# The first phase of a gated decoder layer, rebuilt as slots of one token tile

**Trace summary.** One profiled execution on the slowest core, in us unless ns is written; L12 is line 12 of the kernel. 1 busy time (PEld: TensorE's weight loads), 2 busy tenths in 40 slices (PEclk: granted clock), 3 DMA queues, 4 the chain that ended last, 5 costly groups with the idle time before them and its releaser, 6 DMA issues.

```text
span 1401.2 us, 20991 instructions; the slowest of 8 cores (1394.0 to 1401.2 us)
## 1 busy us (share of the span) xinstructions
PE 1247.0 (89%) x7944; PEld 699.3 (50%) x7944; DVE 633.1 (45%) x934; ACT 430.2 (31%) x716; POOL 80.5 (6%) x95
## 2 busy tenths in 40 slices
PE   1366999799999969999999888999999979999994
PEld 0242333444555636555555444555558854444783
DVE  0391566433056622299838596222226452122334
ACT  1371666300331336345820240111133032111003
POOL 1000000000020000011200000000000000000000
PEclk9957999855999989999999999999999999999997
DMA  8976000670057997510336622444244394543753
GB/s 185 217 151 104 1 1 3 134 117 1 1 100 175 223 214 161 127 31 13 50 95 117 139 58 38 74 77 69 31 65 62 46 206 88 80 60 46 87 65 121
DMA packets 116328, 127.12 MB, mean 91 GB/s; under 512 B 35782, under 2 KB 96838, under 8 KB 116199
## 3 DMA queue, kind: packets, MB, share of 16 engines
q0 software_dynamic: 70640, 67.64, 34.0%
q1 hardware_dynamic: 45591, 58.14, 14.0%
HBM read 171.20 MB, written 23.65 MB: 139 GB/s over the span
## 4 chain that ended last, share of the span: by engine, by line
PE 73%; DMA 9%; DVE 8%; issue 5%; ACT 3%; SPq 1%; DVEq 0%; POOL 0%; ACTq 0%; POOLq 0%
PE ps L344 21%; PE ps L627 11%; PE ps L621 11%; PE ps L651 9%; PE ps L439 4%; PE ps L455 4%; DMA ADA<-w_ada 3%; DMA qd<-Q 2%; PE ps L479 2%; PE ps L480 2%; PE ps L598 2%; ACT sqj L816 1%; PE ps L401 1%; DMA WS<-w_s 1%; PE ps L518 1%
## 5 line engine op out<-in xcount | busy, mean ns | idle before, releaser
L344 PE MATMUL ps<-hT,WH 128*128 128x512 bf16 (+1 forms) x1280 | 243.1, 349 | 0.3 <-ACT U L667 0.3
L621 PE MATMUL ps<-h2T,W 128*128 128x512 bf16 (+1 forms) x880 | 182.2, 350 | 7.1 <-DVE X L1132 4.2
L627 PE MATMUL ps<-h2T,W 128*128 128x512 bf16 (+1 forms) x880 | 181.4, 349 | 3.7 <-DVE X L1132 3.7
L1111 DVE TENSOR_TENSOR ACTB<-ps,SG 128x512 bf16<-128x512 f32 (+1 forms) x110 | 67.2, 611 | 251.6 <-PE ps L627 246.0
L344 PEld LDWEIGHTS ps<-hT,WH 128*128 128x128 bf16 x1280 | 114.8, 98 | 117.5 <-issue 3.9
L651 PE MATMUL ps<-W,ACTB 128*128 128x256 bf16 x1496 | 165.3, 273 | 3.5 <-DVE X L1132 1.6
L651 PEld LDWEIGHTS ps<-W,ACTB 128*128 128x128 bf16 x1496 | 146.1, 98 | 21.4 <-issue 4.7
L808 ACT ACTIVATE SG<-ps 128x512 f32<-128x512 f32 (+1 forms) x110 | 58.5, 533 | 256.6 <-PE ps L621 256.6
L621 PEld LDWEIGHTS ps<-h2T,W 128*128 128x128 bf16 x880 | 79.8, 98 | 92.3 <-issue 11.4
L627 PEld LDWEIGHTS ps<-h2T,W 128*128 128x128 bf16 x880 | 79.9, 98 | 88.9 <-issue 7.2
L455 PE MATMUL ps<-hT,W 128*128 128x512 bf16 (+1 forms) x320 | 64.1, 355 | 4.7 <-ACT U L713 4.7
(11 more groups left out here) (174 smaller groups left out, 1454.9 us busy)
## 6 DMA issues: line engine op xcount, KB each, us to landing
W<-w_ffn_in POOLq DMA_DIRECT2D x20, 1024.0 KB, 14.8
ADA<-w_ada POOLq DMA_DIRECT2D x6, 2048.0 KB, 28.9
W<-w_ffn_out POOLq DMA_DIRECT2D x8, 1408.0 KB, 13.2
xin<-xc SPq DMA_DIRECT2D x17, 512.0 KB, 13.1
X<-xp SPq DMA_DIRECT2D x17, 512.0 KB, 10.4
y<-X SPq DMA_DIRECT2D x17, 512.0 KB, 2.9
WH<-w_in POOLq DMA_DIRECT2D x8, 1024.0 KB, 10.2
xd<-GP SPq DMA_DIRECT2D x8, 712.0 KB, 7.1
```

Of the source, the lines that this page charges most:

```text
L344: m = pe.matmul(bank(b)[:, 0:w], lhsT=wh[:, k, (j % 4) * 128:(j % 4 + 1) * 128], rhs=src(k, s), start=k == 0, stop=k == KC - 1)
L621: m = pe.matmul(bank(bg)[:, 0:w], lhsT=wv[:, k, jj * 128:(jj + 1) * 128], rhs=h2T[:, k, l0:l0 + w], start=k == 0, stop=k == KC - 1)
L627: m = pe.matmul(bank(bu)[:, 0:w], lhsT=wv[:, k, 512 + jj * 128:512 + (jj + 1) * 128], rhs=h2T[:, k, l0:l0 + w], start=k == 0, stop=k == KC ...
L1111: dve.tensor_tensor(out=ACTB[:, j, l0:l0 + w], in0=bank(bu)[:, 0:w], in1=SG[n % 2][:, 0:w], op=ALU.mult).then_inc(*up("actb", g, j, li))
```

**Timings so far.**

| what | value |
|---|---|
| time, median of 3 runs | 1404.91 us (1401.9 to 1405.68) |
| profiled execution: time, span | 1402.2 us, 1401.2 us |
| TensorE busy (matmul) | 1247.0 us, 89% |
| VectorE, ScalarE, GpSimd busy | 633.1, 430.2, 80.5 us |
| VectorE, statistics of v, 128x512, twice a tile | 0.69 and 0.68 us each |
| VectorE, mixing product 128x512, twice a tile | 0.69 us each |
| DMA of `ADA` blocks 0 and 1 on the chain of waits | 4.34 to 51.7 us |
| first matmul of v | 122.7 us |
| first matmul of the mixing | 277.85 us |

**Task.**

```python
mod = silu(c) @ w_ada + b_ada
sh1, sc1, gt1, sh2, sc2, gt2 = split(mod, 6)
h = rmsnorm(x, g_norm1) * (1 + sc1) + sh1
proj = h @ w_in + b_in                 # [u | v | ga | gb | gate A | gate B], 1024 columns each
u, v = split(gelu(z), 2)
v = layernorm(v, ln_v_g, ln_v_b)
a = u * (tril(W_s[g]) @ v + b_s[g])    # within chunks of 128 tokens, 4 groups of features
# ... conv branch, merge, output projection, second norm, SwiGLU feed-forward, final norm
```

**Change tried.** The stages from the first norm to the mixing become 18 slots. In slot i TensorE does the v matmuls of tile i, the transposes of tile i+3, two blocks of u of an earlier group of four tiles, and the mixing of tile i-6; five mixing tiles are left for the gb stage, which also takes three blocks of the modulation instead of two. The modulation of a prompt tile is eight operations of 128x128 with a scale and a shift per feature. The inverse roots are taken on GpSimd as powers, not on ScalarE as square roots. Each pair of one-row bias matmuls becomes one matmul with 128 rows that are zero but for two. The weights of the first two modulation blocks come in four parts, and those of v and u are asked for behind them at once. Two buffers take the place of three for `BT` and `VR`, three of two for `Q`, six of eight for `XIN`.

```diff
+    SLOTS = []
+    for i in range(NTT + 1):
+        us = []
+        if 2 <= i:
+            sq, q = (i - 2) // 4, (i - 2) % 4
+            us = [(sq, 2 * q), (sq, 2 * q + 1)]
+        if i == NTT:
+            us += [(4, j) for j in range(KC)]
+        SLOTS.append((i if i < NTT else None, us, [i - 6] if i >= 6 else []))
+    MIXTAIL = {1: 12, 3: 13, 5: 14, 7: 15, 9: 16}
...
+        def first_norm(tt):
+            p = tt + 1 if tt < 3 else 2
+            pe.wait_ge(*at("n1_xn", tt))
+            claim(2 * p, 2 * p + 1)
+            for c in range(KC):
+                m = pe.transpose(chunks(p)[:, c, :], XN[tt % 2][:, c * 128:(c + 1) * 128], ident32)
+            m.then_inc(*up("n1_tp", tt))
+            freed[2 * p] = freed[2 * p + 1] = ("hT", tt)
+
+        def mix(tt):
+            pe.wait_ge(*at("nB", tt))
+            for jg in range(2):
+                b = 6 + jg
+                claim(b)
+                pb = bank(b).rearrange("p (j t) -> p j t", j=4)
+                gi = 0 if tt < 16 else 1
+                bs = bsHL[:, gi, :].rearrange("p (g t) -> p g t", g=4)[:, 2 * jg:2 * jg + 2, :]
+                pe.matmul(pb.rearrange("p (g d) t -> p g d t", d=2), lhsT=onesz,
+                          rhs=bs.unsqueeze(2).to_broadcast([128, 2, 2, 128]), start=True, stop=False)
+                for jj in range(4):
+                    j = jg * 4 + jj
+                    m = pe.matmul(pb[:, jj, :], lhsT=nB[:, tt, j * 128:(j + 1) * 128],
+                                  rhs=(WT if tt < 16 else WTS)[:, j // 2, :], start=False, stop=jj == 3)
+                m.then_inc(*up("mix_mm", tt, jg))
+                freed[b] = ("mixed", tt, jg)
...
+        for i, us, ms in SLOTS:
+            if i is not None:
...
                 for h in range(2):
...
+                    claim(2 + h)
+                    out = bank(2 + h)
...
+                    pe.matmul(out, lhsT=onesz, rhs=bvHL[:, h * 512:(h + 1) * 512], start=True, stop=False)
                     for k in range(KC):
...
+                        m = pe.matmul(out, lhsT=hT[:, k, i * 128:(i + 1) * 128], rhs=WH[h][:, k, :], start=False, stop=k == KC - 1)
                 m.then_inc(*up("v_mm", i))
...
+                freed[2] = freed[3] = ("v_gelu", i)
+                if i + 3 < NTT:
+                    first_norm(i + 3)
...
+            for m_ in ms:
...
+                mix(m_)
         ada(2)
...
+            if x in MIXTAIL:
...
+                mix(MIXTAIL[x])
+            if x in (11, 18, 25):
+                ada(3 + (x - 11) // 7)
...
+        def first_norm(tt):
+            pt = chunks(tt + 1 if tt < 3 else 2)
+            dve.wait_ge(*at("n1_tp", tt))
+            if tt < 16:
+                for c in range(KC):
+                    o = dve.tensor_scalar(out=hT[:, c, tt * 128:(tt + 1) * 128], in0=pt[:, c, :],
+                                          scalar1=modT[:, M_G1 * 8 + c, 16:17], scalar2=modT[:, M_SH1 * 8 + c, 16:17],
+                                          op0=ALU.mult, op1=ALU.add)
+                o.then_inc(*up("hT", tt))
+                return
...
+        for i, us, ms in SLOTS:
+            if i is not None and i >= 2:
+                v_norm(i - 2)
+            if i is not None and i + 3 < NTT:
+                first_norm(i + 3)
...
+            for m in ms:
+                mixed(m)
...
+        for q in range(4):
+            pool.dma_start(out=ADB[q], in_=wa3[:, :, q * 512:(q + 1) * 512]).then_inc(*up(f"d_adb{q}", by=16))
+        for h in range(2):
+            pool.dma_start(out=WH[h], in_=wi3[:, :, 1024 + h * 512:1536 + h * 512]).then_inc(*up(f"d_h{h}", "v", by=16))
+        pool.dma_start(out=wview(1, KC, 1024), in_=wi3[:, :, 0:1024]).then_inc(*up("d_w1", "u", by=16))
```

More of the change, by code:

```diff
@@ L26 @@
 NST = len(ST512)
-NXIN = 8
+NXIN = 6
 NA = 178
@@ L163, in program @@
     SA = sb("SA", [128, KC, T], BF16, OFF_B)
+    ADB = [sb(f"ADB{i}", [128, KC, 512], BF16, OFF_B + i * 8192) for i in range(4)]
     ADA = [sb(f"ADA{i}", [128, KC, 1024], BF16, OFF_D + i * 16384) for i in range(2)]
[L165 to L169, removed]
     VEC = sb("VEC", [NVEC, D], F32, OFF_S)
     CC = sb("CC", [17, D], F32, OFF_S + 4096)
-    WS32 = sb("WS32", [128, 4, 128], F32, OFF_S + 12288)
-    WTf = sb("WTf", [128, 4, 128], F32, OFF_S + 14336)
+    LVG = sb("LVG", [128, D], F32, OFF_S)
+    LVB = sb("LVB", [128, D], F32, OFF_S + 4096)
+    XN = [sb(f"xn{i}", [128, D], F32, OFF_S + 8192 + i * 4096) for i in range(2)]
     A8 = sb("A8", [8, 4, 8], F32, OFF_S + 16384)
@@ L176, in program @@
     O1 = sb("O1", [8, 4, 128], F32, OFF_S + 16384 + 640)
[L177 to L185, removed]
+    XIN = [sb(f"xin{i}", [128, D], F32, OFF_D + i * 4096) for i in range(NXIN)]
+    VR = [sb(f"vr{i}", [128, D], F32, OFF_D + 24576 + i * 4096) for i in range(2)]
+    WS32 = sb("WS32", [128, 4, 128], F32, OFF_D + 32768)
+    WTf = sb("WTf", [128, 4, 128], F32, OFF_D + 34816)
+    bvHL = sb("bvHL", [128, D], BF16, OFF_D + 36864)
+    bsHL = sb("bsHL", [128, 2, 512], BF16, OFF_D + 38912)
+    SQJ = sb("sqj", [128, D], BF16, OFF_D + 40960)
+    r32 = [sb(f"r32_{i}", [64, D], F32, OFF_C + i * 6144) for i in range(2)]
+    rhi = [sb(f"rhi_{i}", [64, D], BF16, OFF_C + i * 6144 + 4096) for i in range(2)]
     GP = sb("GP", [128, KC, 16, NA], BF16, OFF_D)
     CA = [sb(f"CA{i}", [128, D], F32, OFF_S + 8192 + i * 4096) for i in range(2)]
[L188 to L191, removed]
+    BT = [sb(f"BT{i}", [128, 12, 8, 16], BF16, OFF_T + i * 3072) for i in range(2)]
+    TW = [sb(f"TW{i}", [128, 48, 16], BF16, OFF_T + 6144 + i * 1536) for i in range(2)]
+    X16 = [sb(f"X16_{i}", [128, 8, NA], BF16, OFF_T + 9216 + i * 2880) for i in range(3)]
+    Q = [sb(f"Q{i}", [128, 8, NO], BF16, OFF_T + 17856 + i * 2816) for i in range(3)]
     GF32 = sb("GF32", [128, KC, 160], F32, OFF_T + 26624)
@@ L247, in merged @@
         return out
[L249 to L259, removed]
+    SLOTS = []
[8 more added lines that the diff above has]
+    MIXTAIL = {1: 12, 3: 13, 5: 14, 7: 15, 9: 16}
     CP = [14 + (7 * H) // 2 for H in range(NHALF)]
-    BP = {0: 2, 1: 4, 2: 6}
+    BP = {0: 2, 1: 4}
     MID = []
@@ L270, in program @@
                 MID.append(("cv", H))
-                MID.extend(("bt", z) for z in (2 * H + 3, 2 * H + 4) if z < 2 * NHALF)
+                MID.extend(("bt", z) for z in (2 * H + 2, 2 * H + 3) if z < 2 * NHALF)
         if x == 42:
@@ L391, in tensor_engine @@
         pe.wait_ge(*at("dve_prep", "cT"))
[L392 to L426, removed]
+        first_norm(0)
+        for blk in range(2):
+            pm = bank(blk)[:, 0:KC * 17].rearrange("p (j s) -> p j s", j=KC)
+            for h in range(2):
+                pe.wait_ge(*at(f"d_adb{2 * blk + h}"))
+                for j in range(4 * h, 4 * h + 4):
+                    for k in range(KC):
+                        m = pe.matmul(pm[:, j, :], lhsT=ADB[2 * blk + h][:, k, (j % 4) * 128:(j % 4 + 1) * 128], rhs=cT[:, k, :],
+                                      start=k == 0, stop=k == KC - 1)
+            m.then_inc(*up("ada_mm", blk))
+            freed[blk] = ("mod", blk, 0)
+            first_norm(1 + blk)
@@ L427, in tensor_engine @@
+        wu = wview(1, KC, 1024)
+        pw = PS[0][:, 0:512].rearrange("p (g t) -> p g t", g=4)
+        po1 = PS[0][0:8, 512:1024].rearrange("p (g t) -> p g t", g=4)
         first_u = True
-        for kind, i, b in VU:
-            if kind == "v" and i < NTT:
+        for i, us, ms in SLOTS:
+            if i is not None:
+                if i == 0:
+                    pe.wait_ge(*at("dve_prep", "bvL"))
                 pe.wait_ge(*at("hT", i))
[L431 to L435, removed]
-                for h in range(2):
-                    out = PS[b][:, h * 512:(h + 1) * 512]
+                for h in range(2):
+                    claim(2 + h)
+                    out = bank(2 + h)
+                    if i == 0:
+                        pe.wait_ge(*at(f"d_h{h}", "v"))
+                    pe.matmul(out, lhsT=onesz, rhs=bvHL[:, h * 512:(h + 1) * 512], start=True, stop=False)
@@ L443, in tensor_engine @@
                 m.then_inc(*up("v_mm", i))
-                freed[2 * b] = freed[2 * b + 1] = ("v_gelu", i)
-            elif kind == "u":
-                j, s = i // NST, i % NST
+                freed[2] = freed[3] = ("v_gelu", i)
+                if i + 3 < NTT:
+                    first_norm(i + 3)
+            if i == 0:
+                claim(0, 1)
+                pe.wait_ge(*at("dve_prep", "WSp"))
+                for g in range(4):
+                    m = pe.transpose(pw[:, g, :], WS32[:, g, :], ident32)
+                m.then_inc(*up("pe_prep", "ws_tp"))
+                pe.wait_ge(*at("d_a8"))
+                pe.wait_ge(*at("pool_prep", "Rm"))
+                for g in range(4):
+                    m = pe.matmul(po1[:, g, :], lhsT=A8[:, g, :], rhs=Rm, start=True, stop=True)
+                m.then_inc(*up("pe_prep", "o1_mm"))
+            elif i == 1:
```

(197 more changed lines are left out.)

190 lines of the change are left out of this document (45 added, 145 removed).

**Outcome.** Faster: a run takes 6.3% less time than it did.

The change made the kernel faster: 1316.55 us (1313.4 to 1318.17) against 1404.32 us before (medians of four executions each), a ratio of 0.9374 (95% interval 0.9352 to 0.9396), 88 us less. It lies at the upper edge of the forecast range, 26.6 us above the forecast time.

The account below looks back on a forecast made before the run. Before, stages running one behind the other bound the kernel; folded into slots paced by TensorE, 294 us become about 161 us, and the 133 us saved, less 18 us, lead to 1290 us, range 1268 to 1318 us.

Parts of the forecast that it names:

- The slots: From first norm to mixing, folded into tile slots: TensorE paces them at 9 to 10 us each, VectorE needing about 8 us.
- The 161 us of matmul work: From the modulation at 56 us: v, u, transposes and mixing together come to about 161 us.
- The way to the other side: Slots serialise through the single transpose buffer: 17 slots take 306 us, kernel ends at about 1425 us; slower 0.03.
- the 294 us of before: The kernel of before reaches the gb stage at about 350 us, 294 us after the modulation at 56 us.
- The waits for weights: 18 us taken off for v and u weights at the start, gb weights at the end and a stretched gb stage.
- The conv buffers: Changed numbers of conv buffers, two for three and three for two, were counted as nothing.
- the allowance: The 18 us taken off for waits for v, u and gb weights and for a stretched gb stage.
- the folding: Stages from first norm to mixing folded into tile slots: about 161 us in place of 294 us.
- these 133 us: Time saved between the modulation and the gb stage, before 18 us are taken off for waits and a stretched gb stage.

**Why the prediction was right in kind and 27 us short.**

**The main cause of the 88 us** is the form of the mixing bias. Before, every 128 columns of the mixing took one useful matmul and two with a single row; that stage took 73 us with the granted clock at 0.50 although TensorE was never idle in it. The kernel before with the bias as one matmul of 128 rows, and nothing else changed, took 1352.6 us (one execution), 52 us less, and its mixing stage 22 us; the kernel after with the one-row matmuls put back into its slots took 1362.2 us, 46 us more.

The lower clock is the smaller part of this. First a stretch of that stage in the kernel before (busy us of the five engines, then the granted clock, 0.50), then two of its useful matmuls, four groups of three apart, which is one bank of 512 columns; then, from the kernel before with the new bias alone, two bias matmuls one bank apart, while its clock was still at 0.50 to 0.52:

```profile
300.00:340.00 40.00, 40.00 (x224) 16.84 (x223) 12.74 (x19) 0.00 (x0) 0.00 (x0) 0.50 0.16 23
```

```profile
278.43 0.22 PE ps L479
...
280.59 0.22 PE ps L479
```

```profile
280.76 0.43 PE ps L477
...
281.61 0.43 PE ps L477
```

At the same granted clock a bank takes 2.16 us with one-row matmuls and 0.85 us with the one bias matmul, an estimated 44 to 45 us less for 34 banks. The other 6 to 7 us of the 51 us by which the stage became shorter came after the clock rose to 1.00, some 4 us into it.

The next parts are smaller: with the norm of all tiles ahead of the slots again the kernel after took 1333.5 us (16 to 17 us more), with two Q buffers 1330.5 us (11 to 14 us more). That leaves 5 to 15 us by subtraction, but the parts were measured against different kernels and need not add up. Three things in the change were not isolated. The bias of v is one matmul instead of two: the pair moved TensorE on by 0.54 us, the one matmul by 0.21 us (lines below, before and after), an estimated 11 us for 34 pairs. The mask preparation took 22 us before, 14.7 us of them on the chain of waits for the load of `w_s`, and now lies inside the first slots. The inverse roots as powers on GpSimd are the third. Against all these gains stand the waits for weights further down.

```profile
140.79 0.32 PE ps L441
141.33 1.83 PE ps L439 x8
```

```profile
149.68 0.22 PE ps L442
149.89 1.73 PE ps L444 x8
...
158.77 0.22 PE ps L442
```

**The slots, right.** I said that TensorE would pace them at 9 to 10 us each, with VectorE at 8 us beside it. A full slot took 9.1 us (from 149.68 to 158.77 us, lines above), and in the middle of the slots TensorE was busy all the time and VectorE 17 of 20 us:

```profile
140.00:160.00 20.00, 20.00 (x119) 10.75 (x117) 17.24 (x35) 10.55 (x16) 4.52 (x7) 1.00 0.00 1
```

The 161 us of matmul work that I summed for v, u, transposes and mixing came to 157.9 us with five mixing tiles still to come. The way to the other side, VectorE's 8 us behind TensorE's 10 us in each of 17 slots, 306 us in all, did not come: the transposes, with their single buffer, show no idle time before them. The 1425 us that I gave for it do not follow from its own terms, either: 306 us are 12 us more than the 294 us of before, which makes 1417 us, or 1435 us with the 18 us of waits.

**The waits for weights, wrong in size.** I took 18 us off for the v and u weights, the gb weights and a stretched gb stage, a figure that I had worked out from no row. TensorE waited 59.8 us: 21.0 for v weights, 24.8 for gb weights, 14.0 for the sixth modulation block. What I left out is when a load is asked for: GpSimd now computes the inverse roots and issues the loads, in one order, and the gb loads were issued 24 us late, behind a root that waited for VectorE. With those loads and the sixth block issued earlier the kernel took 1293.1 to 1296.0 us, 21 us less. What remains of these two waits is mostly the time of the transfers: the modulation blocks that TensorE waited for landed 19 and 25 us after they were issued.

**The conv buffers, wrong at zero.** I counted three buffers Q for the output of the conv in place of two, and two buffers `BT` in place of three, as nothing. In the kernel before, between 440 and 520 us, ScalarE waits 34 us in all for the store of Q to land, and TensorE 12 us for ScalarE:

```profile
ACT Q L733 <- DMA qd<-Q: 34.2, 5, 11.9
...
PE ps L526 <- ACT Q L733: 12.4, 1, 12.4
```

With the third Q buffer the first wait is gone and the second is 0.4 us; taking the buffer away again costs 11 to 14 us. The `BT` buffers were not tried alone.

**The sum.** 1290 us forecast, plus 42 us of waits beyond the allowance, minus 11 to 16 us of conv stage, is 1316 to 1321 us; 1316.55 us was measured. The moments of the two traces say much the same: the lead of the kernel after at the end of the gb stage was to be 115 us (133 less 18) and was 71 us, and 18 us came back by the end. That the time fell inside the range, which ended at 1318 us, is luck: two errors of opposite sign partly cancelled, and without the gain of the third Q buffer, which I had counted as nothing, the time is 1330.5 us.

**What I credited to the folding** was in large part not folding. I gave the whole difference, 294 us down to 161 us, to stages that run inside one another, although the sum itself had the cheap bias in it. The mixing left as its own stage, only with the 128-row bias, shrinks from 73 to 22 us, so 51 of these 133 us need no slots, and neither do the estimated 11 us of the v bias; of the mixing, folding saves what is left of it after 0.9 us a tile, some 7 us (22 less 17 times 0.86), an estimate from the two traces.

**The modulation in eight operations** is worth nothing by itself: 1315.0 us with two operations of 1.23 us, 1316.55 us with eight. It lies on an engine that is not the one that paces the slots.

**What to carry to other kernels.**

Look at the granted clock and at the rows of the matmuls before trusting a busy share of 100%: a bias added by one-row matmuls can cost more than the product it is added to, and one matmul with 128 rows, zero but for two, can replace eight. When an engine that issues loads is given arithmetic as well, write down for each load the last thing that stands ahead of it in that queue, and put a load ahead of any arithmetic that waits for another engine. Before a change that alters how many buffers there are, look whether a wait of the profile names the store that frees them.

**What the runs showed of the hardware.**

One-row matmuls of 128 columns among 128-row ones: at a granted clock of 1.00, 0.15 us from start to start at each change of the number of rows and 0.07 us between two of one row, so that a group of three (one of 128 rows, two of one) takes 0.37 us. At 0.50 such a group took 0.54 us in the kernel before. The Trainium skill, "TensorE: Matmul & The Clock Gate", section "Why this matters for your kernels", gives a single matmul of 32 rows the same time as one of 128. No run here has matmuls of 32 rows. The one-row matmuls that follow each other come near such a rule, at 0.07 us where 128 columns take 0.05 us by the 0.215 us per 512 columns of the v stage, an estimate; where the number of rows changes the trace does not, since three 128-row matmuls would take 0.16 us by the same estimate, not 0.37 us.

The granted clock at 0.50, the lower of its two levels, for 73 us under a TensorE that was busy without a gap, in the stage of alternating 128-row and one-row matmuls; with 128-row matmuls in the same place it rose to 1.00 some 4 us after the first. In the slots with one-row matmuls put back it dipped to 0.59 in the 512-column matmuls right behind one mixing tile and stayed at 1.00 behind another.

By the profile, which is rough for GpSimd, a power of one column (128x1) took 0.55 us in the mean for the first norm and 1.27 us for the v norm, between 55 and 255 us of the kernel after; why they differ was not tried. VectorE's second v pass waited 8.9 us in all for it.
